# First mixer of a two-block network: projection tiles grouped by pair of heads, attention products between the tiles, output in two passes

## What was changed

The projection tiles are reordered: forget logits first, then for each of the three pairs of heads its sb keys, sb queries, fox keys, fox queries, sb values, fox values, then the pool inputs. The products of a pair are laid between later tiles, each a fixed number of tiles after its inputs, and ScalarE and VectorE get their steps in matching places. PSUM banks are dealt out anew (tiles in 0 and 1, attention in 2 to 7). The heads are normed pair by pair. The output has two passes of four feature blocks each: the first over the pairs 0 and 1, the second over the pool features and pair 2. The second block's output already had this form, and the functions are now shared.

```diff
-KS0, QS0, VS0, VF0, FL0, KF0, QF0, U0 = 0, 3, 6, 9, 12, 13, 16, 19
+FL0, U0 = 0, 19
+KS, QS, KF, QF, VS, VF = (tuple(range(n, U0, 6)) for n in range(1, 7))
-MIXER_ORDER = {1: (0, 1, 5, 6, 7, 2, 3, 4)}
+MIXER_ORDER = {1: (5, 2, 6, 3, 0, 1, 7, 4), 2: (4, 5, 6, 7, 0, 1, 2, 3)}
...
@@ TensorE
             for t in range(TILES1):
-                if t == VF0 + 4:
...
-                if t == VF0 + 7:
-                    pe.wait_ge(S("v1_copied"), 3)
-                    sb_logits(0)
-                if t == TILES1 - 1:
...
-                    fox_scores(0)
+                r, at = (t - 1) // 6, (t - 1) % 6
+
+                if at == 0 and r > 0:
+                    sb_sums(r - 1)
+                    if r > 1:
+                        head_sums(r - 2)
+                if at == 1 and r > 0:
+                    turn_values(r - 1)
+                if at == 2 and r > 0:
+                    fox_turn(r - 1)
+                    sb_values(r - 1)
+                if at == 3 and 0 <= r < 3:
+                    sb_logits(r)
+                if at == 4 and r > 0:
+                    fox_values(r - 1)
+                if at == 5 and 0 <= r < 3:
+                    fox_scores(r)
                 pe.wait_ge(S("w_split"), T_IN1 + t + 1)
...
-            for r in range(3):
-                sb_sums(r)
-                fox_turn(r)
...
-                    fox_scores(r + 1)
+            fox_turn(2)
+            sb_values(2)
+            projected(TILES1 - 1)
+            pe.wait_ge(S("normed"), normed("mixer1", 3))
+            out_part(1, 0, 0, 0)
+            out_part(1, 0, 0, 1)
+            fox_values(2)
+            out_part(1, 0, 1, 0)
             pe.wait_ge(S("pool_diff"), 1)
+            pe.wait_ge(S("fox_weights"), 3)
...
+            out_part(1, 0, 1, 1)
+            head_sums(2)
+            out_part(1, 0, 2, 0)
...
+            out_part(1, 0, 3, 1)
+            pe.wait_ge(S("normed"), normed("mixer1", KT - 1))
+            for n in range(4):
+                out_part(1, 1, n, 0)
+                out_part(1, 1, n, 1)
@@ ScalarE
+            for t in range(TILES1):
+                split_hi(T_IN1 + t + SLOTS)
+                r, at = (t - 1) // 6, (t - 1) % 6
...
+                if at == 0 and r > 0:
+                    values_by_token(r - 1)
+                    if r > 1:
+                        round_heads(r - 2)
+                if at == 1 and r > 0:
+                    fox_weights(r - 1)
+                if at == 2 and 0 <= r < 3:
+                    sb_logarithms(r)
+                if at == 4 and r > 0:
+                    head_squares(r - 1)
+                if at == 5 and 0 <= r < 3:
+                    if r > 0:
+                        head_root(r - 1)
+                    fox_exps(r)
+                    sb_weights(r)
@@ VectorE, behind each tile's copy and split_lo
+                if at == 0 and r > 0:
+                    fox_scaled(r - 1)
+                    if r > 1:
+                        heads_normed(r - 2)
+                if at == 1 and r > 1:
+                    rest_heads(r - 2)
+                if at == 1 and 0 < r < 3:
+                    keep_sb(r - 1)
+                if at == 3 and 0 <= r < 3:
                     sb_negated_logs(r)
+                    if r > 0:
+                        keep_fox(r - 1)
+                if at == 4 and 0 <= r < 3:
                     fox_maxima(r)
+            pool_windows()
+            keep_sb(2)
+            split_lo(T_OUT1 + 4)
+            keep_fox(2)
```

More of the change, by code:

```diff
@@ L41 @@
 MIXED = 14
-OUT2_BANKS = (3, 6, 7, 2)
+OUT_BANKS = {1: (0, 1, 2, 3), 2: (3, 6, 7, 2)}
 TILES2 = 25
@@ L360, in build_program @@
         hsq, at = carve(at, 6, SEQ)
+        early_at = at - 2 * FT * SEQ
+        early, at = carve(early_at, 2, 4, SEQ, mem=gap)
+        vtok_pairs = vtok.rearrange("p k (x r j) d -> p k x r (j d)", x=2, r=3)
         f0_flat = f0.rearrange("p j t -> p (j t)")
@@ L510, in _ @@
             table(vec, vecs, VEC_AT["fox_gain"][0], VEC_AT["mu"][0], "tables_landed")
-            pool.wait_ge(S("proj1_ready"), 5)
-            table(cst, consts, CONST_AT["causal1"][0], CONST_SECOND, "tables_landed")
+            pool.wait_ge(S("proj1_ready"), 3)
+            table(cst, consts, CONST_AT["causal1"][0], CONST_SECOND, "masks_landed")
             pool.wait_ge(S("gate_ready"), 3)
@@ L575, in first_gate @@
                     pe.wait_ge(S("w_split"), t_up + 1)
-                    early = (KT - 1, KT - 2)[layer - 1]
-                    for k in range(early):
+                    ahead = KT - 2
+                    for k in range(ahead):
                         sum_square(name, k)
                     for k in range(KT):
-                        if k == early:
-                            for late in range(early, KT):
+                        if k == ahead:
+                            for late in range(ahead, KT):
                                 sum_square(name, late)
@@ L647, in half_of, with projected @@
                 return slice(HD * (h % 2), HD * (h % 2) + HD)
+            def projected(t):
+                pe.wait_ge(S("proj1_copied"), t + 1)
             def sb_logits(r):
-                q = [proj[half_of(j), QS0 + r, META:CTX] for j in range(2)]
-                k = [proj[half_of(j), KS0 + r, :] for j in range(2)]
+                projected(QS[r])
+                q = [proj[half_of(j), QS[r], META:CTX] for j in range(2)]
+                k = [proj[half_of(j), KS[r], :] for j in range(2)]
                 kw = dict(stop=True, skip_group_check=True)
+                if r > 0:
+                    pe.wait_ge(S("sb_weights"), r)
+                    pe.wait_ge(S("fox_weights"), r)
+                pe.matmul(ps[0:META, 4, 0:SEQ], k[0][:, 0:META], q[0], start=True, **kw)\
+                    .then_inc(S("first_head_logits"), 1)
                 for j in range(2):
-                    pe.matmul(ps[:, j, 0:SEQ], k[j][:, META:META + P], q[j], start=True, **kw)
+                    pe.matmul(ps[:, 2 + j, 0:SEQ], k[j][:, META:META + P], q[j], start=True, **kw)
                 for j in range(2):
[L658 to L661, removed]
+                    pe.matmul(ps[:, 2 + j, SEQ:SEQ + P], k[j][:, META + P:CTX], q[j][:, P:SEQ], start=False, **kw)
+                pe.wait_ge(S("first_head_logits"), r + 1)
+                pe.matmul(ps[0:META, 4, SEQ:2 * SEQ], k[1][:, 0:META], q[1], start=False, **kw)\
+                    .then_inc(S("sb_logits"), 1)
             def sb_sums(r):
+                pe.wait_ge(S("tables_landed"), 32)
                 pe.wait_ge(S("sb_logs"), r + 1)
                 for j in range(2):
-                    a_all = ps[:, j, 0:SEQ]
-                    b_all = ps[:, j, SEQ:SEQ + P]
-                    m_all = ps[0:META, 2 + j, 0:SEQ]
+                    a_all = ps[:, 2 + j, 0:SEQ]
+                    b_all = ps[:, 2 + j, SEQ:SEQ + P]
+                    m_all = ps[0:META, 4, j * SEQ:(j + 1) * SEQ]
                     nl_a, nl_b, nl_m = sb_nl[:, j, 0:SEQ], sb_nl[:, j, SEQ:SEQ + P], sb_nlm[:, j, :]
@@ L682, in fox_scores @@
             def fox_scores(r):
-                q = [proj[half_of(j), QF0 + r, META:CTX] for j in range(2)]
-                k = [proj[half_of(j), KF0 + r, :] for j in range(2)]
+                projected(QF[r])
+                pe.wait_ge(S("masks_landed"), 16)
+                pe.wait_ge(S("decay_sums"), 1)
+                if r > 0:
+                    pe.wait_ge(S("fox_weights"), r)
+                q = [proj[half_of(j), QF[r], META:CTX] for j in range(2)]
+                k = [proj[half_of(j), KF[r], :] for j in range(2)]
                 for t, (c0, nk) in enumerate(((0, META + P), (META + P, CTX))):
                     for j in range(2):
-                        pe.matmul(ps[:, 4 + j, c0:c0 + nk], q[j][:, t * P:(t + 1) * P], k[j][:, 0:nk],
+                        pe.matmul(ps[:, 5 + j, c0:c0 + nk], q[j][:, t * P:(t + 1) * P], k[j][:, 0:nk],
                                   start=True, stop=False, skip_group_check=True)
@@ L695, in fox_scores, with turn_values @@
                 mm.then_inc(S("fox_scores"), 1)
+            def turn_values(r):
+                projected(VF[r])
+                pe.wait_ge(S("fox_masked"), r + 1)
+                for x, t in enumerate((VS[r], VF[r])):
+                    for kt in range(2):
+                        pe.transpose(ps[:, 5, (2 * kt + x) * P:(2 * kt + x + 1) * P],
+                                     proj[:, t, META + kt * P:META + (kt + 1) * P], C("ident"))
+                    mm = pe.transpose(ps[0:META, 6, x * P:(x + 1) * P], proj[:, t, 0:META], C("ident"))
+                mm.then_inc(S("v1_turned"), 1)
             def fox_turn(r):
                 pe.wait_ge(S("fox_probs"), r + 1)
+                pe.wait_ge(S("v1_copied"), r + 1)
+                pe.wait_ge(S("sb_weights"), r + 1)
                 for j in range(2):
                     row = s_row[:, j, :]
[L702 to L706, removed]
```

(254 more changed lines are left out.)

184 lines of the change are left out of this document (34 added, 150 removed).

## What the kernel has to compute

```python
a = rmsnorm(h, norm1[i])
proj = a @ w_in[i]
u, qf, kf, vf, fl, qs, ks_, vs = jnp.split(proj, IN_SPLITS, axis=-1)
y_pool = multiscale_pool_mixer(u, pool_w[i], pool_scale[i])   # windows 2, 4, 8, 16
log_f = jax.nn.log_sigmoid(fl + forget_bias[i])
y_fox = forgetting_attention(qf, kf, vf, log_f)      # 6 heads of 64: softmax with decay
y_fox = head_rmsnorm(y_fox, fox_out_gain[i], FOX_HEADS)
y_sb = stick_breaking_attention(qs, ks_, vs)         # 6 heads: log sigmoids, summed, exp
y_sb = head_rmsnorm(y_sb, sb_out_gain[i], SB_HEADS)
h = h + jnp.concatenate([y_pool, y_fox, y_sb], axis=-1) @ w_out[i]
a = rmsnorm(h, norm2[i])
h = h + (jax.nn.silu(a @ w_gate[i]) * (a @ w_up[i])) @ w_down[i]
```

## Where the time went without the edit

| what | before |
|---|---|
| median of 3 runs | 801.39 us (799.5 to 803.55) |
| the profiled execution | 805.23 us, its span 803.4 us |
| TensorE busy | 761.3 us, 95% of the span |
| VectorE, ScalarE busy | 505.3 us (63%), 412.4 us (51%) |
| 20 to 80 us: TensorE busy | 58.3 of 60 us |
| 100 to 170 us: DMA | at most 2 GB/s |

### Profiler output for the unedited kernel

One profiled execution on the slowest core, in us unless ns is written; L12 is line 12 of the kernel. 1 busy time (PEld: TensorE's weight loads), 2 busy tenths in 40 slices (PEclk: granted clock), 3 DMA queues, 4 the chain that ended last, 5 costly groups with the idle time before them and its releaser, 6 DMA issues.

```text
span 803.4 us, 16425 instructions
## 1 busy us (share of the span) xinstructions
PE 761.3 (95%) x6618; PEld 682.8 (85%) x6618; DVE 505.3 (63%) x911; ACT 412.4 (51%) x725; POOL 5.6 (1%) x13
## 2 busy tenths in 40 slices
PE   6999798889999999999899999989999999999996
PEld 5999555489888889999799899889798888889996
DVE  4556633155889998445656795444567999996443
ACT  5335224446556666333778755133356666665331
POOL 0000000000000000000100000000000000000000
PEclk9999857789999999999999999999999999999999
DMA  6654300013666555545143331410234655545431
GB/s 217 229 195 159 106 0 1 0 53 120 248 213 237 208 201 171 203 164 201 53 158 112 133 129 49 145 69 4 102 115 153 210 182 184 204 168 204 170 144 52
DMA packets 16738, 113.78 MB, mean 142 GB/s; under 512 B 2000, under 2 KB 2128, under 8 KB 3632
## 3 DMA queue, kind: packets, MB, share of 16 engines
q1 hardware_dynamic: 15984, 109.22, 38.3%
q0 software_dynamic: 704, 3.85, 1.4%
HBM read 112.01 MB, written 1.05 MB: 141 GB/s over the span
## 4 chain that ended last, share of the span: by engine, by line
PE 84%; DVE 6%; ACT 5%; DMA 2%; issue 2%; SPq 0%; DVEq 0%; ACTq 0%
PE ps L548 17%; PE ps L533 13%; PE ps L535 12%; PE ps L534 12%; PE ps L550 9%; PE ps L846 5%; DMA ring<-in_weights 2%; DVE w_lo L1811 2%; PE ps L928 1%; ACT w_hi L1343 1%; PE ps L984 1%; PE ps L807 1%; PE ps L692 1%; PE ps L913 1%; PE ps L672 1%
## 5 line engine op out<-in xcount | busy, mean ns | idle before, releaser
L1811 DVE TENSOR_TENSOR w_lo<-ring,w_hi 128x1024 fp32r<-128x1024 f32 x194 | 237.2, 1224 | 125.8 <-ACT w_hi L1343 124.6
L1343 ACT ACTIVATE w_hi<-ring 128x1024 fp32r<-128x1024 f32 x194 | 204.3, 1055 | 139.0 <-PE ps L535 121.7
L548 PE MATMUL ps<-acts,w_hi 128*128 128x512 f32 x704 | 246.9, 394 | 1.2 <-DVE f L2047 1.2
L550 PE MATMUL ps<-acts,w_lo 128*128 128x256 f32 x704 | 197.4, 280 | 0.0
L533 PE MATMUL ps<-acts,w_hi 128*128 128x256 f32 (+1 forms) x496 | 149.5, 301 | 12.3 <-DVE acts L1819 8.5
L548 PEld LDWEIGHTS ps<-acts,w_hi 128*128 128x128 f32 x704 | 132.1, 188 | 31.5 <-issue 1.5
L535 PE MATMUL ps<-acts,w_lo 128*128 128x256 f32 (+1 forms) x496 | 144.0, 290 | 0.0
L534 PE MATMUL ps<-acts,w_hi 128*128 128x256 f32 (+1 forms) x496 | 143.9, 290 | 0.0
L550 PEld LDWEIGHTS ps<-acts,w_lo 128*128 128x128 f32 x704 | 132.3, 188 | 0.1
L533 PEld LDWEIGHTS ps<-acts,w_hi 128*128 128x128 f32 x496 | 97.1, 196 | 17.8 <-issue 11.8
L533 PE MATMUL ps<-hid_hi,w_hi 128*128 (+1 forms) x352 | 99.6, 283 | 0.0
(11 more groups left out here) (336 smaller groups left out, 883.2 us busy)
## 6 DMA issues: line engine op xcount, KB each, us to landing
ring<-in_weights SPq DMA_DIRECT2D x101, 1024.0 KB, 4.8
res<-in_xT SPq DMA_DIRECT2D x2, 544.0 KB, 4.2
ring<-in_weights SPq DMA_DIRECT2D x2, 512.0 KB, 4.7
cst<-in_consts POOLq DMA_DIRECT2D x1, 1024.0 KB, 5.3
out_features<-yT SPq DMA_DIRECT2D x4, 256.0 KB, 2.0
cst<-in_consts POOLq DMA_DIRECT2D x1, 945.5 KB, 8.8
vec<-in_vecs POOLq DMA_DIRECT2D x1, 677.0 KB, 4.2
cst<-in_consts POOLq DMA_DIRECT2D x1, 656.0 KB, 6.1
```

The source lines that it names most:

```text
L548: pe.matmul(ps[:, bank, :].rearrange("p (x t) -> p x t", x=2), w_hi[:, slot, k, :], acts[:, :, at, 0:SEQ], start=(k == 0), stop=(k == KT - ...
L550: return pe.matmul(ps[:, bank, 0:SEQ], w_lo[:, slot, k, :], act_hi[:, at, 0:SEQ], start=False, stop=(k == KT - 1), skip_group_check=True)
L1343: act.activation(w_hi[:, t % SLOTS].rearrange("p k c -> p (k c)"), ring[:, b % RING, half].rearrange("p k c -> p (k c)"), ACT.Copy)\
L1811: dve.tensor_tensor(w_lo[:, t % SLOTS].rearrange("p k c -> p (k c)"), ring[:, b % RING, half].rearrange("p k c -> p (k c)"), w_hi[:, t % S ...
```

## Timing with the edit

The edit saved 3.1% of the run time.

| | before | after |
|---|---|---|
| median | 802.19 us (4 runs) | 776.51 us (4 runs, 775.25 to 778.21) |
| the profiled execution, its span | 803.4 us | 776.4 us |
| TensorE busy | 761.3 us | 744.7 us |
| first sums of squares behind the output start at | 189.20 us | 162.94 us |

The ratio of the times is 0.9686, with a 95% interval of 0.9655 to 0.9716: 25.7 us less. It all comes ahead of the first sums of squares, which start 26.3 us earlier; from there to the end it is 614.2 us before and 613.5 us after.

A forecast was written before the change was run, and what follows sets the result against it. TensorE bounds the kernel, by its work, then by waits that lower its clock. Attention 71.7 to 42 us (29 less), output 3 less, last projection tile and stall about 4 less, new stalls 3 more: net 33, so 768 us (757 to 779).

The forecast's parts named there:

- attention at full clock: Between the last projection tile and the first output product, attention laid between tiles runs at full clock: 29 us less.
- the 42: Full-clock attention behind the projection, replacing 71.7 us: three sums 17.1, two blocks 18.0, half a block 4.5, pool and head sums 2.7.
- few new waits: New TensorE stalls, mainly where the last pair's values wait for VectorE's pool windows: 3 us taken off the gain.
- the tile products: Output starting at full clock, some 3 us shorter; last projection tile at half clock and the stall before it, about 4 back.
- The way to be slower: In-order ScalarE and VectorE queues delay tiles; half of 21 run at half clock (26 us), attention stretches to 63: near 816 us.

## Afterwards

### Why the prediction was right, and which term was off

The forecast was 768 us, between 757 and 779; measured were 776.51 us, near the upper end of the range.

**The cause.** The gain of 25.7 us comes from TensorE's waits in the attention, once as idle time and once more through its clock. Between TensorE's wait near 22 us and the sums of squares behind the output, TensorE's idle time fell from 14.7 to 3.8 us, and the same attention products from 65.6 to 47.9 us, since the granted clock no longer falls to 0.51 as it did from 102 to 126 us and from 138 to 146 us. That the clock is a cost of its own, and that its long falls hang on the waits, was shown by filling the waits of the kernel before with products that nobody reads and moving nothing: 786.83 us instead of 803.08, with attention at 48.6 us. The Trainium skill says under "TensorE: Matmul & The Clock Gate", section "Why this matters for your kernels", that long idle gaps between bursts of matmuls bring the clock back to half rate. The trace before agrees for the first fall, with 0.51 in the 24 us behind a wait of 3.79 us. The second fits less well: the forecast had the clock fall after the waits, but here it fell at about 135.7 us, 0.2 us ahead of the wait of 2.41 us. What began that fall is open; with the waits filled it did not come, and the granted clock was 1.00 from 125 to 150 us.

**Right: attention at full clock.** The forecast took a pair's products from the rows at full clock and set 42 us for what came behind the projection, instead of 71.7 us with its waits. Taken over the whole stretch, attention came to 47.9 us; without the turning of the values and the first pair's logits and scores, 6.5 us, which the 42 did not hold, that is 41.4 us. A pair's sums came to 5.5 us against the 5.7 forecast. One term was misread: the pool and head sums were halved from 5.4 to 2.7 us as if all of them had run at the half clock, but their granted clock was 0.69 on average (152.77 to 158.15 us), and with the waits filled they took 3.6 us. In the changed kernel, where tile products overlap them, their records come to 2.3 us.

**Right: few new waits.** 3 us were set aside, and 3.8 us came. Their place was given as the last pair's wait for the pool windows, and there was none: the first output tile, slow as it was, covered it. With all the output put behind the last pair's norm, that wait is there, with 6.26 us. Two waits of 1.09 and 1.10 us stood ahead of turning pairs 1 and 2, because ScalarE did the head root (the root for the norm) of the pair before ahead of the exponentials, and sat idle 5.35 and 5.41 us for its sums. With these two steps swapped the waits were gone and the kernel took 773.02 us. The third, 1.62 us ahead of the output, is for pair 1's low parts, which VectorE makes behind a weight split.

**Off: the tile products, by about 7 us.** The forecast was a gain of 33 us, and the two traces show 26.7 from the wait near 22 us to the sums of squares. The forecast let the output begin at full clock and so become 3 us shorter, and the end of the projection give back about 4, of which some 2 are a tile at half clock. Together the tiles should have lost about 5 us; they gained 1.9 us. The output's products took 25.3 us against 25.4 us before (163.75 to 189.20), and 22.7 us in the kernel with filled waits, where they ran at full clock. Of the 2.6 us above that, 1.8 are its first tile, which again ran at half clock behind the waits: 4.64 us against a mean of 2.84 in the filled kernel. The other 0.8 us are spread over the tiles behind it, the second of which is cut in two by the pool products. The half-clock projection tile only moved, to 111.45 us, with 4.64 us. And a cost was not priced at all: 24 tile products at their pitch of 0.126 us are 3.02 us, while a tile that stands between attention products takes 3.13 us (49.48 to 52.61) to 3.42 us. Taking 3.02 us for each of the 19 projection tiles behind the first wait from their 63.9 us, and about 1.7 us for the low clock at the start and 1.6 us for the tile at 111 us, leaves some 3 us for these seams. The two tiles of 3.42 us each stand right behind a head sum, which overlaps their first product, so that a part of theirs may be the head sum's.

**The way to be slower**, near 816 us, had the waits of ScalarE and VectorE passed on to the tiles, TensorE stopped in every pair and half of the 21 projection tiles at the half clock. Stops of this kind did appear, twice, but with 1.1 us each, and past 22.07 us TensorE never waited for a split tile. Past 26.4 us one projection tile of the 21 ran at the half clock.

**The first output pass as cover** was part of the gain in a way that the forecast did not price by itself but folded into its 3 us of new stalls: with all the output put behind the last pair's norm the kernel took 786.60 us, with waits of 6.26 and 3.60 us that the first pass covers otherwise.

### What to carry to other kernels

Where TensorE waits, price the stretch in two parts: its idle time, and the same products at the clock it has with the waits gone, read from rows at the higher level. Here the second was the larger, 17.7 against 10.9 us. Give independent products to the last dependent chain too, and in the order of ScalarE's and VectorE's steps put the one that feeds TensorE ahead of the one that waits for TensorE. Then add a tenth of a microsecond or more for every change between kinds of products, as seen here.

### What the runs showed of the hardware

- The clock can be low with no wait near it: in the kernel with filled waits the granted clock is 0.55 from 108 to 110 us and 0.59 from 110 to 112 us, TensorE busy throughout and with no idle time above 0.15 us since 90.42 us. In the changed kernel it falls between 111 and 112 us (0.85 there, 0.50 in the next), over 18 us behind the last wait. In the kernel before, the second long fall begins so too: 1.00 from 134 to 135 us, 0.84 from 135 to 136 us, the wait following at 135.9 us. All three times the fox scores with their decay products of 6 rows come just ahead or beside it; but the same scores at 38 and 72 us in the changed kernel are followed by a clock of 1.00. Whether these products bring the fall was not tried by itself, and its cause stays open.
- A tile's 24 products between attention products took 3.13 to 3.42 us, against 3.02 us at their pitch in a row: 0.1 to 0.4 us more per tile, at a granted clock of 1.00.
